# Gate/up of two feed-forward layers: seven block products in place of eight for two K pairs

**Profiler page.** How to read it: one execution, slowest core, us unless ns; L and a number is a source line. 1 busy time by engine, 2 the same in 40 slices (tenths; PEclk the granted TensorE clock), 3 DMA queues, 4 the chain that set the end, 5 groups by cost and what they waited for, 6 DMA issues and landing times.

```text
span 2065.3 us, 24754 instructions
## 1 busy us (share of the span) xinstructions
PE 2042.7 (99%) x9422; PEld 1696.5 (82%) x9422; DVE 1113.1 (54%) x1168; ACT 963.4 (47%) x1212; POOL 25.6 (1%) x34
## 2 busy tenths in 40 slices
PE   8999999999999999999999999999999999999998
PEld 6888888889888878888888888778888888888887
DVE  5454544456554574456655665564544454555554
ACT  5444444445444454445555544454444444444443
POOL 0000000000000000000100000000000000000000
PEclk9999999999999999999999999999999999999999
DMA  7555556556556645555554556555556555565553
GB/s 256 195 188 193 183 188 197 189 158 224 185 179 203 212 159 187 183 184 163 163 162 144 166 199 205 165 192 191 183 186 199 187 184 189 164 230 199 182 189 128
DMA packets 194019, 383.83 MB, mean 186 GB/s; under 512 B 6385, under 2 KB 14754, under 8 KB 193442
## 3 DMA queue, kind: packets, MB, share of 16 engines
q1 hardware_dynamic: 193490, 379.77, 56.1%
q10 hardware_dynamic: 464, 3.15, 0.4%
HBM read 380.80 MB, written 2.10 MB: 185 GB/s over the span
## 4 chain that ended last, share of the span: by engine, by line
PE 95%; DVE 2%; ACT 1%; DMA 1%; issue 1%; POOL 0%; DVEq 0%; ACTq 0%
PE acc L422 31%; PE acc L424 31%; PE acc L423 30%; PE tp L449 2%; DVE w_lo L973 1%; PE tp L623 1%; PE tp L597 1%; DMA gain<-in_ffn_norm_post 1%; PE tp L607 0%; ACT w_hi L710 0%; ACT junk L749 0%; DVE xs L1046 0%; DVE stage L1000 0%; DMA xs<-in_x 0%; ACT h_hi L735 0%
## 5 line engine op out<-in xcount | busy, mean ns | idle before, releaser
L973 DVE TENSOR_TENSOR w_lo<-raw,w_hi 128x1024 fp32r<-128x1024 f32 x744 | 905.8, 1224 | 854.7 <-ACT w_hi L710 838.6
L710 ACT ACTIVATE w_hi<-raw 128x1024 fp32r<-128x1024 f32 x744 | 784.6, 1059 | 910.4 <-PE acc L424 908.7
L422 PE MATMUL acc<-w_hi,h_hi 128*128 128x512 f32 (+1 forms) x2080 | 811.8, 390 | 9.2 <-DVE w_lo L973 7.0
L424 PE MATMUL acc<-w_hi,h_lo 128*128 128x512 f32 (+1 forms) x2080 | 803.9, 386 | 0.0
L423 PE MATMUL acc<-w_lo,h_hi 128*128 128x512 f32 (+1 forms) x2080 | 802.9, 386 | 0.0
L422 PEld LDWEIGHTS acc<-w_hi,h_hi 128*128 128x128 f32 x2080 | 390.9, 188 | 87.5 <-issue 8.2
L424 PEld LDWEIGHTS acc<-w_hi,h_lo 128*128 128x128 f32 x2080 | 390.8, 188 | 77.6
L423 PEld LDWEIGHTS acc<-w_lo,h_hi 128*128 128x128 f32 x2080 | 391.2, 188 | 73.9
L422 PE MATMUL acc<-w_hi,a_hi 128*128 128x512 f32 x688 | 268.2, 390 | 0.6 <-DVE w_lo L973 0.6
L424 PE MATMUL acc<-w_hi,a_lo 128*128 128x512 f32 x688 | 267.7, 389 | 0.0
L423 PE MATMUL acc<-w_lo,a_hi 128*128 128x512 f32 x688 | 267.7, 389 | 0.0
(11 more groups left out here) (95 smaller groups left out, 574.8 us busy)
## 6 DMA issues: line engine op xcount, KB each, us to landing
raw<-in_ffn_w_in SPq DMA_DIRECT2D x158, 1024.0 KB, 5.0
raw<-in_w_in SPq DMA_DIRECT2D x68, 1024.0 KB, 5.2
raw<-in_ffn_w_out SPq DMA_DIRECT2D x56, 1024.0 KB, 5.1
raw<-in_ffn_w_out SPq DMA_DIRECT2D x40, 768.0 KB, 4.3
raw<-in_w_out SPq DMA_DIRECT2D x16, 1024.0 KB, 5.0
raw<-in_ffn_w_in SPq DMA_DIRECT2D x16, 768.0 KB, 4.4
raw<-in_w_branch_diff SPq DMA_DIRECT2D x8, 1024.0 KB, 5.0
raw<-in_w_branch_swa SPq DMA_DIRECT2D x8, 1024.0 KB, 5.1
```

Of the source, the lines that this page charges most:

```text
L422: nc.tensor.matmul(o, xh, wh, start=first, stop=False)
L424: mm = nc.tensor.matmul(o, xl, wh, start=False, stop=last)
L710: nc.scalar.activation(w_hi[:, s % 4], raw[:, g % 4, s % 2 * 2:s % 2 * 2 + 2], ACT.Copy)\
L973: nc.vector.tensor_tensor(w_lo[:, s % 4], raw[:, g % 4, s % 2 * 2:s % 2 * 2 + 2], w_hi[:, s % 4].bitcast(F32), ALU.subtract).then_inc(lo_r ...
```

**Old kernel.**

| what | value |
|---|---|
| time, median of 3 | 2068.7 us (2067.83 to 2068.89) |
| time of the profiled execution | 2067.05 us |
| its span | 2065.3 us |
| TensorE matmul (PE) busy | 2042.7 us, 99% |
| TensorE weight load (PEld) busy | 1696.5 us, 82% |
| VectorE (DVE) busy | 1113.1 us, 54% |
| ScalarE (ACT) busy | 963.4 us, 47% |
| granted TensorE clock | 0.999 |
| DMA | 383.83 MB, mean 186 GB/s |
| share of the chain that ended last | PE 95%, DVE 2%, ACT 1%, DMA 1%, issue 1% |

**Task.**

```python
def swiglu(h, w_in, w_out):
    gu = h @ w_in                       # (256, 2048) @ (2048, 2 * 5504)
    g, u = jnp.split(gu, 2, axis=-1)
    return (jax.nn.silu(g) * u) @ w_out

h = rmsnorm(x, ffn1_norm_pre[l])
x = x + 0.5 * rmsnorm(swiglu(h, ffn1_w_in[l], ffn1_w_out[l]), ffn1_norm_post[l])
...
h = rmsnorm(x, ffn2_norm_pre[l])
x = x + 0.5 * rmsnorm(swiglu(h, ffn2_w_in[l], ffn2_w_out[l]), ffn2_norm_post[l])
```

**Patch.** For K tiles 2q and 2q+1 (q = 0, 1) of column pairs 1 to 8, the products of two token tiles with two K tiles and of two K tiles with gate and up columns are a 2x2 by 2x2 block product. It is done with seven block products over combinations of h (made once per FFN: comb) and of weight blocks (made by VectorE per pair: block_sums). Three kinds of sub-step are new: SHARED (four blocks of a K pair, run in the up side of the pair before, 6 matmuls each half), CROSS (6 matmuls) and CORNER (3 matmuls). Pairs 1 to 7 have 20 sub-steps instead of 16. Products that serve several outputs are copied from PSUM by ScalarE and added or subtracted by VectorE (fixes, gate_out, and two more operations before the stage tile). The up side of odd pairs accumulates in two banks of tp. The loops over pairs are written out in place of hardware loops.

```diff
+FAST = 2
+FAST_PAIRS = range(1, 9)
+STD, CROSS, CORNER, SHARED = range(4)
+
+
+def pair_slots(i):
+
+    gate = [(STD, g) for g in range(4)]
+    up = [(STD, 0), (STD, 1), (STD, 2), (STD, 3)]
+    if i in FAST_PAIRS:
+        gate = [(STD, 1), (CROSS, 0), (STD, 2), (STD, 3)]
+        up = [(STD, 1), (CORNER, 0), (STD, 2), (STD, 3)]
+    if i + 1 in FAST_PAIRS:
+        up = up[:2] + [(SHARED, 0), up[2], (SHARED, 1), up[3]]
+    return gate, up
+
+
...
+        def up_banks(i):
+
+            return [acc[:, 1, m, :] if i % 2 == 0 else tp[:, 2 + m, :] for m in range(MT)]
...
+                def odd_tiles(j, col):
+                    sp.wait_ge(lo_ready, 2 * j - 6)
+                    src = w[0:2 * FAST * P, col:col + CW].rearrange("(k two p) n -> p k two n", two=2, p=P)
+                    sp.dma_start(raw[:, j % 4, 0:4:2, :], src[:, :, 1, :]).then_inc(raw_in[j % 4], 16)
+
+                def three_blocks(j, q, i):
+                    sp.wait_ge(lo_ready, 2 * j - 6)
+                    src = w[2 * q * P:(2 * q + 1) * P, :].rearrange("p (g n) -> p g n", g=2)
+                    sp.dma_start(raw[:, j % 4, 0:2, :], src[:, :, i * CW:(i + 1) * CW]).then_inc(raw_in[j % 4], 16)
+                    src = w[(2 * q + 1) * P:(2 * q + 2) * P, D_FF + i * CW:D_FF + (i + 1) * CW]
+                    sp.dma_start(raw[:, j % 4, 2, :], src).then_inc(corner_in[q], 16)
+
...
+                def block(o, x, s, t, width, first, last):
+                    wh, wl = w_hi[:, s % 4, t, 0:width], w_lo[:, s % 4, t, 0:width]
+                    nc.tensor.matmul(o[:, 0:width], x[0], wh, start=first, stop=False)
+                    nc.tensor.matmul(o[:, 0:width], x[0], wl, start=False, stop=False)
+                    return nc.tensor.matmul(o[:, 0:width], x[1], wh, start=False, stop=last)
+
+                def from_comb(c, q):
+                    return comb_hi[:, c, q, :], comb_lo[:, c, q, :]
+
+                def side(i, at, slots, banks, shared_banks, before):
+                    width = CW if i < PAIRS else TAIL
+                    n = 2 * len(slots)
+                    for j in range(n):
+                        kind, arg, half = kind_of(at + j)
+                        s = 8 * b8 + at + j
+                        if j in before:
+                            before[j]()
+                        pe.wait_ge(lo_ready, s + 1)
+                        if kind == STD:
+                            for m in range(MT):
+                                for t in range(2):
+                                    mm = block(banks[m], from_h(4 * arg + 2 * half + t, m), s, t, width,
+                                               j == t == 0, j == n - 1 and t == 1)
+                        elif kind == CROSS:
+                            for m in range(MT):
+                                mm = block(banks[m], from_h(2 * half + 1, m), s, m, CW, False, False)
+                        elif kind == CORNER:
+                            mm = block(banks[0], from_comb(3, half), s, 0, CW, False, False)
+                        elif half == 0:
+                            block(gate_bank[0], from_h(2 * arg, 0), s, 0, CW, arg == 0, arg == FAST - 1)
+                            mm = block(shared_banks[0], from_comb(0, arg), s, 1, CW, arg == 0, arg == FAST - 1)
+                        else:
+                            block(gate_bank[1], from_comb(2, arg), s, 0, CW, arg == 0, arg == FAST - 1)
+                            mm = block(shared_banks[1], from_comb(1, arg), s, 1, CW, arg == 0, arg == FAST - 1)
+                        mm.then_inc(multiplied, 1)
+
+                def begin_shared(i):
+                    pe.wait_ge(acc_free[0], 2 * (uses[0] + i + 1))
+                    if i == 0:
+                        pe.wait_ge(comb_ready, k + 1)
+                        pe.wait_ge(cols_copied, 2)
+                    if uses[1] + i > 0:
                         pe.wait_ge(acc_free[1], 2 * (uses[1] + i))
-                        turn_stage(pc + 2 * (i - 1))
-                    return hook
-                pair(0, CW, hooks, range(SKEW))
-                with pe.Fori(1, PAIRS) as i:
-                    pair(i, CW, {1: turn_last(i)})
-                pair(PAIRS, TAIL, {1: turn_last(PAIRS)})
+
...
+                        side(i, GATE_AT[i], gate, gate_bank, None, {1: lambda: turn_last(i)})
+                    if i in FAST_PAIRS:
+                        pe.wait_ge(shared_read, fast_count(k, i + 1))
+                    elif uses[1] + i > 0:
+                        pe.wait_ge(acc_free[1], 2 * (uses[1] + i))
+                    begun = up.index((SHARED, 0)) if (SHARED, 0) in up else None
+                    side(i, UP_AT[i], up, up_banks(i), up_banks(i + 1),
+                         {2 * begun: lambda: begin_shared(i)} if begun else {})
...
+            def ffn_split(b8, k, p):
+
+                s = 8 * b8 + p + LEAD
+                g = s // 2
+                kind, arg, half = kind_of(p + LEAD)
+                if s % 2 == 0:
+                    act.wait_ge(raw_in[g % 4], 16 * (g // 4 + 1))
+                if kind in (CROSS, SHARED):
+                    act.wait_ge(sums_ready, sums_count(k, p + LEAD))
+                act.wait_ge(multiplied, s - 3)
+                if kind == SHARED and half == 1:
+                    nc.scalar.activation(t2[:, arg, :], raw[:, g % 4, 3, :], ACT.Copy)
+                n = 1 if kind == CORNER else 2
+                nc.scalar.activation(w_hi[:, s % 4, 0:n], raw[:, g % 4, s % 2 * 2:s % 2 * 2 + n], ACT.Copy)\
+                    .then_inc(hi_ready, 1)
+
...
+                def round_comb():
+                    act.wait_ge(combined, f + 1)
+                    nc.scalar.activation(comb_hi[:], comb[:], ACT.Copy).then_inc(comb_hi_ready, 1)
+
+                def copy_shared(i, j):
+                    act.wait_ge(multiplied, 8 * b8 + UP_AT[i] + j)
+                    for m in range(MT):
+                        nc.scalar.activation(gate_fix[:, m, :], acc[:, 0, m, :], ACT.Copy).then_inc(shared_copied, 1)
+
+                for i in range(PAIRS + 1):
+                    width = CW if i < PAIRS else TAIL
+                    if i == 0:
+                        steps(b8, 8, {**hooks, 7: round_comb})
+                        act.wait_ge(root_ready, root_count(R_PRE[k]))
+                    else:
+                        ffn_steps(b8, f, GATE_AT[i], UP_AT[i] - GATE_AT[i], last_hi(i))
+                    act.wait_ge(turned, pc + 2 * i)
+                    act.wait_ge(multiplied, 8 * b8 + UP_AT[i])
+                    for m in range(MT):
+                        if i in FAST_PAIRS:
+                            act.wait_ge(acc_free[0], 2 * (uses[0] + i) + m + 1)
+                            nc.scalar.activation(stage[:, m, :], gate_fix[:, m, :], ACT.Silu,
+                                                 scale=root[:, R_PRE[k], m:m + 1]).then_inc(gated, 1)
+                        else:
+                            nc.scalar.activation(stage[:, m, 0:width], acc[:, 0, m, 0:width], ACT.Silu,
+                                                 scale=root[:, R_PRE[k], m:m + 1]).then_inc(acc_free[0], 1)
+                    up = pair_slots(i)[1]
+                    before = {}
+                    if (SHARED, FAST - 1) in up:
+                        done = 2 * up.index((SHARED, FAST - 1)) + 2
+                        before[done] = lambda: copy_shared(i, done)
+                    ffn_steps(b8, f, UP_AT[i], GATE_AT[i + 1] - UP_AT[i], before)
...
+            def block_sums(b8, k, r):
+
+                kind, arg, half = kind_of(r)
+                g = (8 * b8 + r) // 2
+                v = raw[:, g % 4]
+                if kind == CROSS:
+                    if half == 0:
+                        dve.wait_ge(raw_in[g % 4], 16 * (g // 4 + 1))
+                    nc.vector.tensor_tensor(v[:, 2 * half + 1, :], v[:, 2 * half, :], t2[:, half, :],
+                                            ALU.add).then_inc(sums_ready, 1)
+                elif kind == SHARED and half == 0:
+                    uses = [i for i in FAST_PAIRS if UP_AT[i - 1] < r]
+                    dve.wait_ge(raw_in[g % 4], 16 * (g // 4 + 1))
+                    dve.wait_ge(corner_in[arg], 16 * (len(FAST_PAIRS) * k + len(uses)))
+                    link(nc.vector.tensor_tensor(v[:, 2, :], v[:, 2, :], v[:, 1, :], ALU.add))
+                    nc.vector.tensor_tensor(v[:, 1:4:2, :], v[:, 0:1, :].to_broadcast([P, 2, CW]), v[:, 1:3, :],
+                                            ALU.add).then_inc(sums_ready, 1)
+
+            def ffn_split(b8, k, p):
+                s = 8 * b8 + p + LEAD
+                g = s // 2
+                block_sums(b8, k, p + LEAD + 1)
+                n = 1 if kind_of(p + LEAD)[0] == CORNER else 2
+                dve.wait_ge(hi_ready, s + 1)
+                nc.vector.tensor_tensor(w_lo[:, s % 4, 0:n], raw[:, g % 4, s % 2 * 2:s % 2 * 2 + n],
```

(207 more changed lines are left out.)

**Predicted.** TensorE was taken to bound the kernel: 2068.7 - 21.8 (matmuls removed) + 10 (waits at and soon after the second shared sub-step) + 8 (stage tile) + 1 (FFN starts) = 2066 us, between 2052 and 2079.

**Outcome.** New time over old: 0.9957, so close to no change.

The kernel with the change took 2059.27 us (median of 6 runs, 2058.93 to 2059.54), the kernel before 2068.4 us (2067.83 to 2069.06) beside it. The ratio is 0.9957, with a 95% interval of 0.9947 to 0.9968: faster by 9.1 us, or 0.43%.

What follows compares the result with a forecast made beforehand.

Steps and rivals of the forecast that it cites:

- TensorE bounds the stage and the change takes 21.8 us off it: Gate/up: matmuls start every 0.227 us without gap; 96 fewer in all save 21.8 us, and no other term shortens the path.
- TensorE is late by 0.5 us, in 14 pairs: Second shared sub-step: copy (0.6), w_hi (1.06), w_lo (1.22) and 0.3 us of handovers overrun a 2.72 us window by 0.5.
- VectorE is late by another 0.2 us, 14 times: Soon after the second shared sub-step: VectorE's next sums, about 1.9 us, make it late by 0.2 in seven pairs per FFN.
- The stage tile comes 0.5 us late in 16 pairs: Pair's end: four VectorE operations, about 2.75 us, while TensorE turns the tile one sub-step (2.72) later; 16 x 0.5 = 8 us.
- The FFN starts cost 1 us: Start of each FFN, with combinations of h: a cost of 1 us in the sum.
- Loads stay hidden: Loads have seven sub-steps of room and should stay hidden.
- VectorE has enough time on average: Added work of some 14 us of VectorE per 42 us of matmuls, where the split took 229 of 500 us, fits on average.

**Why the prediction was right, and in which terms it was off.**

Measured: 9.1 us faster (2068.4 to 2059.27 us). The main cause is that TensorE, which sets this kernel's time, issues 96 matmuls of 0.227 us fewer, worth 21.8 us. With the two waits that came along both moved out of the way, 19.8 us of them showed (2067.55 to 2047.74 us on one chip). As the change was made, two short waits in the changed pairs, 7.4 and 3.2 us by the experiments that removed them (7.4 and 3.1 by the matmuls' distances in their traces), and some smaller ones took 12.7 us back.

The prediction was 2066 us, a gain of 2.7 us, in a range from 2052 to 2079 that reached to both sides of no change. The gain was over three times as large, and that single number lay within 0.2% of no change, which the measured time did not. The range held it because it was wide; the mechanism was right, and two of its costs were too high.

- **TensorE bounds the stage and the change takes 21.8 us off it.** Right. The count fell from 9422 to 9326 and the usual distance of full matmuls stayed 0.227 us.
- **In the second of the two sub-steps of the shared block that follows the short corner ones, TensorE is late by 0.5 us, in 14 pairs, as the chain copy, w_hi, w_lo is longer than the 2.72 us of work it has left.** Right in place, cause and size. The trace shows 0.55 us: the matmul started 0.43 us late, where the prediction's own terms give 0.46, and the one behind it another 0.11 late, which the prediction did not have. With the copy to t2 moved behind the w_hi ahead of it the pause was gone and the time was 2051.84 us, 7.4 us less. With the corner sub-steps made twice as long the pause was gone too, and 21.8 us of added matmuls cost 13.2.
- **Soon after, VectorE is late by another 0.2 us, 14 times, because it makes the next sums of weight blocks.** Too large: it was put at 2.8 us and measured 0.06 us each, 0.8 in all. From the end of one w_lo through the next w_lo, the two sums and a third w_lo VectorE took 4.13 us (226.63 to 230.76). The single durations (1.22 + 0.68 + 1.23 + 1.22) sum to 4.35, which would be 0.27 more than the 4.08 us (1.36 + 2.72) of matmuls in between; but three of the four start some 0.08 us before the recorded end of the one ahead. TensorE, set back by its late matmuls, came at 230.89, 0.13 us after the third w_lo was done. That the prediction's 0.2 us came from such a sum of durations is likely but not on record, and why a w_lo that is done 0.13 us ahead still costs 0.06 us is not shown. With the copy moved and the first pause gone this sub-step still took 0.05 us too long.
- **The stage tile comes 0.5 us late in 16 pairs.** Right mechanism, too large a size: 0.20 us each, 3.2 us instead of 8. This is the term that was mis-sized most. By its own terms (2.75 us of work from 0.3 us behind the pair's end, against 2.72 us) the delay is 0.33 us; for the rest up to 0.5 it gave no reason. Measured, the four operations took 2.61 us, not 2.75, as each starts 0.08 us before its forerunner's recorded end, and TensorE wants the tile 2.52 us behind the start of the first (198.14 to 200.66, one usual distance behind the matmul at 200.43), not 2.42. That leaves 0.09 us, and 0.05 for the handover and 0.06 for a late later transpose were added. With the turn moved one sub-step later the kernel took 3.2 us less.
- **The FFN starts cost 1 us.** Right, 1.1 us. **Loads stay hidden.** They did in gate/up: no load of weights stands among TensorE's waits, though 8.9 MB more were read, and the one wait of ScalarE for such a load (1.3 us) is there before as well.
- **VectorE has enough time on average.** Right. It was busy for 315 of 420 us in the stage, and doubling the corner product, which left VectorE's work at 1331.6 us, removed the pause.

The prediction gave 19 us back; by the times it was 12.7 us and by the two traces 14.2. The too large terms are the two just named, by 2.0 and 4.8 us. "VectorE: DVE Perf Modes" of the Trainium skill, in its section on the TRN2 errata, gives an fp32 tensor_tensor of N elements (N + 151)/0.96 ns, a fixed part of 157 ns for each operation, and 691 ns for 512 elements; worked out from it, an estimate for 1024 elements is 1224 ns. The trace agrees, with means of 680 to 690 and 1222 to 1225. By that formula the two tensor_tensor operations that were added at the end of a pair pay the fixed part twice, as far as they do not overlap; no run here varies it.

What was not settled: the excess at the first wait of the two down projections was 1.0 us in the trace before and 2.3 after, but between 1.1 and 2.4 among the four variants, all with the change in place. VectorE waits there for the gain vector's DMA. The spread is as large as the difference, so the 1.3 us in the ledger cannot be laid to the change.

**What to carry to other kernels.**

When the engine that bounds a kernel gets less work, look at the shortest steps that the change makes, not at the busy shares of the others. Add up the chain from the release of a buffer to its next use and compare it with the work that the bounding engine has left in that window; here a 0.6 us copy on the wrong side of one instruction cost 7.4 us of 21.8. Take such chains from starts and ends in a trace and not from a sum of durations: here four operations in a row took 2.61 us where their durations sum to 2.86, and these 0.25 us are more than the whole delay of 0.20 that was to be forecast. Read stalls from the distance between starts, because the idle times printed for the matmuls showed half of one pause and nothing of the other.

**What the runs showed that was not expected.**

- A pause has a tail on TensorE. After the late matmul, recorded as 0.50 us long instead of 0.39, the next one started 0.34 us later instead of 0.227, which adds 0.11 us to a pause of 0.43 us. An excess of 0.11 us, in a few places of 0.08, stands behind nearly every wait for weights in both traces.
- The block arithmetic itself is almost free where it is hidden: 218 us more of VectorE's and 83 us more of ScalarE's busy time cost, with both waits moved, 2.0 us of the 21.8 by the times and 2.5 by the excess distances in gate/up.
